# A routed-expert layer on one core: a gather of its own for the first expert, and the other rows gathered span by span in a branch of the expert loop

**Trace summary.** One profiled execution on the slowest core, in us unless ns is written; L12 is line 12 of the kernel. 1 busy time (PEld: TensorE's weight loads), 2 busy tenths in 40 slices (PEclk: granted clock), 3 DMA queues, 4 the chain that ended last, 5 costly groups with the idle time before them and its releaser, 6 DMA issues.

```text
span 1724.8 us, 27198 instructions
## 1 busy us (share of the span) xinstructions
PE 1529.9 (89%) x10129; PEld 877.2 (51%) x10130; DVE 764.1 (44%) x1563; ACT 367.2 (21%) x755; POOL 110.6 (6%) x203
## 2 busy tenths in 40 slices
PE   5997999998899999587999898998998998998985
PEld 3775676876566776375444343343343443434343
DVE  2455333344640001664546446265364463545456
ACT  2225112111232000222212122022121121212113
POOL 2111120301002400100000000000000000000000
PEclk8998999998999999788999999999999999999998
DMA  9525314241167234166999999999999999999994
GB/s 338 191 85 190 120 46 151 98 142 66 49 211 251 98 112 181 49 272 236 417 377 426 426 424 426 426 424 426 422 426 424 393 426 425 425 425 426 424 426 174
DMA packets 115091, 494.70 MB, mean 287 GB/s; under 512 B 9947, under 2 KB 27548, under 8 KB 65831
## 3 DMA queue, kind: packets, MB, share of 16 engines
q1 hardware_dynamic: 113426, 493.64, 71.7%
q10 hardware_dynamic: 1608, 0.28, 0.1%
HBM read 487.45 MB, written 6.43 MB: 286 GB/s over the span
## 4 chain that ended last, share of the span: by engine, by line
PE 38%; DMA 9%; DVE 7%; issue 3%; ACT 2%; DVEq 1%; ACTq 0%; SPq 0%
PE ps_moe L2018 26%; DMA ext<-in_w_gate 5%; PE ps_moe L1995 5%; DMA ring<-in_w_down 3%; PE ps_moe L1652 2%; DVE hid L2246 2%; PE ps_moe L2078 2%; DVE h2h L2212 1%; PE ps_moe L2038 1%; PE ps_moe L1964 1%; PE ps_moe L2034 1%; DVE hid L2249 1%; PE ps_moe L2069 1%; DVE work L2221 0%; ACT h2h L1917 0%
## 5 line engine op out<-in xcount | busy, mean ns | idle before, releaser
L761 PE MATMUL ps_mix<-hT,ring 128*128 128x320 f32 x896 | 259.7, 446 | 9.5 <-ACT cbuf L661 6.7
L761 PEld LDWEIGHTS ps_mix<-hT,ring 128*128 128x128 f32 x896 | 172.6, 196 | 85.7 <-issue 12.2
L2018 PE MATMUL ps_moe<-ring,hT_moe 128*64 128x512 f32 x672 | 158.0, 629 | 3.1 <-ACT hT_moe L1934 3.1
L2018 PE MATMUL ps_moe<-ext,xg 128*64 128x512 f32 x672 | 150.3, 604 | 4.0 <-issue 2.9
L2018 PE MATMUL ps_moe<-ring,xg 128*64 128x512 f32 x672 | 147.1, 594 | 0.0
L2246 DVE TENSOR_SCALAR hid<-ps_moe 128x256 f32<-128x256 f32 (+1 forms) x96 | 48.7, 508 | 141.3 <-PE ps_moe L1964 109.6
L2018 PEld LDWEIGHTS ps_moe<-ring,hT_moe 128*64 128x64 f32 x672 | 53.5, 146 | 100.0 <-issue 99.6
L1995 PE MATMUL ps_moe<-ring,hT_moe 128*32 128x256 f32 x1216 | 79.6, 404 | 25.3 <-DMA ring<-in_w_down 19.0
L2018 PEld LDWEIGHTS ps_moe<-ext,xg 128*64 128x64 f32 x672 | 48.3, 140 | 96.2 <-issue 94.3
L2221 DVE TENSOR_TENSOR work<-work,ps_moe 128x640 f32<-128x640 f32 x124 | 96.0, 814 | 1.1
L2018 PEld LDWEIGHTS ps_moe<-ring,xg 128*64 128x64 f32 x672 | 47.1, 137 | 91.0 <-issue 91.0
(11 more groups left out here) (410 smaller groups left out, 2092.7 us busy)
## 6 DMA issues: line engine op xcount, KB each, us to landing
ext<-in_w_gate SPq DMA_DIRECT2D x128, 1024.0 KB, 16.8
ring<-in_w_up SPq DMA_DIRECT2D x128, 1024.0 KB, 17.3
ring<-in_w_down SPq DMA_DIRECT2D x128, 1024.0 KB, 15.6
ring<-in_w_in SPq DMA_DIRECT2D x18, 2048.0 KB, 7.9
ring<-in_w_ada SPq DMA_DIRECT2D x12, 2048.0 KB, 8.9
ext<-in_state_gdn_rec SPq DMA_DIRECT2D x8, 512.0 KB, 6.0
out_rec_sample<-ext SPq DMA_DIRECT2D x8, 512.0 KB, 6.0
ring<-in_w_branch_b SPq DMA_DIRECT2D x2, 2048.0 KB, 8.0
```

Of the source, the lines that this page charges most:

```text
L761: last = nc.tensor.matmul(out, ring[:, place(i), k, P * j:P * j + P], rhs[:, k, :], start=k == 0, stop=k == NC - 1)
L2018: ends = [nc.tensor.matmul(ps[MID * a:MID * a + MID, bank + blk, :], lhs(blk, c), w[:, k, HALF * a:HALF * a + HALF], start=c == 0 and not ...
```

**Starting point.**

| what | value |
|---|---|
| median of 3 runs | 1725.32 us |
| the profiled execution's own time | 1726.82 us |
| its span in the profile | 1724.8 us |
| mean granted TensorE clock | 0.948 of full |
| TensorE busy | 1529.9 us, 89% |
| VectorE busy | 764.1 us, 44% |
| ScalarE busy | 367.2 us, 21% |
| GpSimd busy | 110.6 us, 6% |
| read from HBM | 487.45 MB, 286 GB/s over the span |

**Reference program.**

```python
h2 = rms_norm(x, norm2_w) * (1 + sc2) + sh2
ffn = moe_ffn(h2.reshape(Bn * T, D), w_router, b_router, w_gate, b_gate, w_up, b_up, w_down, b_down)
x = x + g2 * ffn.reshape(Bn, T, D)

def moe_ffn(xf, ...):                      # xf: (320 tokens, 1024)
    logits = xf @ w_router + b_router
    top_val, top_idx = lax.top_k(logits, 4)
    top_w = jax.nn.softmax(top_val, axis=-1)
    ...                                    # rows sorted by expert
    gate = jnp.minimum(xb @ w_gate[e] + b_gate[e], 7.0)
    up = jnp.clip(xb @ w_up[e] + b_up[e], -7.0, 7.0)
    glu = gate * jax.nn.sigmoid(1.702 * gate)
    out = ((up + 1.0) * glu) @ w_down[e] + b_down[e]
    ...                                    # out * top_w, added back to its token
```

**Change tried.** Expert 0 gets a gather of its own: a selection matrix of 128 columns, made from the ranks of column 0 alone, and five products a chunk in place of six (the remainder of the third, 64-row tile lies in the lower half of that tile of `h2h`). Its result goes straight to `xg`. The rows of expert 0 are placed last in the 1280 positions, and positions follow the seats. Expert 0 starts on a semaphore of its own; all engines wait for the seat tables after it. Span 0 is gathered in expert 0 between its up and down products, span i (1 to 4) at the end of seat i, in a branch of the loop. VectorE builds the matrix of span 0, GpSimd those of spans 1 to 4. The seats are dealt anew.

```diff
-                gather_groups(pe, 0, 2)
-                pe.wait_ge(seat_s, SEAT0 + 1)
-                nc.tensor.matmul(ps[:, 7, 0:3 * E], ones[0:E, :], wt[0:E].rearrange("p a e -> p (a e)"),
-                                 start=True, stop=True).then_inc(rank_t, 1)
+                pe.wait_ge(spot_s, 1)
+                for x in range(2):
+                    for c in range(4 * x, 4 * x + 4):
+                        last = gather_chunk(ps[:, x, CAP * (c % 4):CAP * (c % 4) + CAP], c, S_own)
                     last.then_inc(gath_t, 1)
+                    if x == 0:
+                        pe.wait_ge(seat_s, SEAT0 + 2)
+                        nc.tensor.matmul(ps[:, SEAT_BANK, 0:3 * E], ones[0:E, :], table, start=True, stop=True).then_inc(rank_t, 1)
+                pe.wait_ge(seat_s, SEAT0 + 3)
+                nc.tensor.matmul(ps[:, BEGIN_BANK, 0:E], ones[0:E, :], later, start=True, stop=True).then_inc(rank_t, 1)
+
+            def gather_chunk(out, c, S):
+                parts = [(h2h, 0), (h2l, 0), (h2h, 1), (h2l, 1), (h2h, 2)]
+                for k, (rows, tau) in enumerate(parts):
+                    last = nc.tensor.matmul(out, r(adjacent(rows[:, tau, :], c)), r(S[tau]), start=k == 0, stop=k == len(parts) - 1)
+                return last
+
+            def gather_span(pe, i):
+
+                if isinstance(i, int):
+                    pe.wait_ge(gate_s, i + 1)
+                else:
+                    pe.wait_ge(hT_s, 3 * i + 3)
+                pe.wait_ge(spot_s, i + 2)
+                for x in range(2):
+                    for c in range(4 * x, 4 * x + 4):
+                        last = gather_chunk(group_banks(x, i)[:, c % 4, :], c, S_span)
+                    last.then_inc(gath_t, 1)
+                if not isinstance(i, int):
+                    pe.wait_ge(gath_s, 2 * i + OWN_GROUPS + 1)
...
+                left(0)
                 dve.wait_ge(rank_t, 1)
...
+                link(nc.vector.scalar_tensor_tensor(out=spot0[:], in0=ranks[:, :, 0], scalar=-FAR, in1=sel[:, :, 0], op0=ALU.add, op1=ALU.mult))
+                dve.wait_ge(pk, 1)
+                for tau in range(NTILE):
+                    ins = nc.vector.tensor_scalar(r(S_own[tau]), iota[:, 0:CAP], spot0[:, tau:tau + 1], FAR, ALU.subtract, ALU.is_equal)
+                ins.then_inc(spot_s, 1)
+                left(1)
+                left(2)
...
+                build_first_span(dve)
+                dve.wait_ge(seat_s, SEAT0 + 4)
...
+            def build_span(pool, i):
...
                 for tau in range(NTILE):
+                    equal(r(S_span[tau]), tau, 0)
+                for k in range(1, TOPK):
+                    for tau in range(NTILE):
+                        ins = equal(other[tau], tau, k)
...
+                    for tau in range(NTILE):
+                        ins = nc.gpsimd.tensor_tensor(r(S_span[tau]), S_span[tau], other[tau], ALU.add)
...
             def over_passes(eng, body, prologue, epilogue):
 
+                prologue(0)
+                body(0, 0, 0, True)
+                eng.wait_ge(seat_s, SEAT0 + 4)
                 most = eng.value_load(count[0:1, E:E + 1], min_val=0, max_val=T)
-                prologue(0)
-                run_pass(eng, 0, body)
+                run_rest(eng, 0, body)
...
                     by_width(mine, b, up)
+                    if first_of_pass and b == 0:
+                        gather_span(pe, 0)
...
                     by_width(mine, b, down)
-                    if first_of_pass and b == 0:
-                        pe.wait_ge(hT_s, 3)
-                        gather_groups(pe, 2, GROUPS)
-                        pe.wait_ge(gath_s, GROUPS)
-                        by_width(mine, b, lambda blocks: turn_put(i, blocks))
+                    if b == 0 and not first_of_pass:
+                        with pe.If(e < NSPAN):
+                            gather_span(pe, i)
...
-SEATING = ((0, 1, 1, 31), (3, 4, 6, 0), (26, 3, 2, 6), (5, 4, 5, 8), (4, 4, 6, 13), (6, 4, 5, 19), (1, 1, 2, 24), (27, 1, 2, 26),
-           (30, 1, 2, 28), (25, 1, 1, 30))
+SEATING = ((0, 1, 1, 31), (1, 1, 4, 24), (5, 7, 4, 0), (8, 7, 4, 4), (10, 7, 3, 8), (6, 7, 4, 11), (9, 7, 3, 15), (7, 7, 4, 18),
+           (11, 7, 2, 22), (25, 1, 1, 28), (30, 1, 2, 29))
```

More of the change, by code:

```diff
@@ L164, in build @@
         with ExitStack() as under:
-            sb("under_spans", [P, NC * T], under)
-            spans = sb("spans", [P, 2, NTILE, SPAN], under)
-        work = sb("work", [P, 7264])
+            sb("under_put", [P, 6656], under)
+            put = sb("put", [P, 2, T], under)
+        work = sb("work", [P, 7296])
         ext = sb("ext", [P, 4, 2, D])
@@ L1491, in _, with experts @@
         nc.vector.reciprocal(rstd[:], rstd[:]).then_inc(rs_s, 1)
-def experts(nc, t, sb, sem, ring, ext, ident, ones, causal, vecs, adaT, x2T, yacc, brow, rstd, wr, br, order, norm, raw_full, load_piece, spans):
+def experts(nc, t, sb, sem, ring, ext, ident, ones, causal, vecs, adaT, x2T, yacc, brow, rstd, wr, br, order, norm, raw_full, load_piece, put):
     n2w = vecs[:, 8:16]
@@ L1502, in experts @@
     first = sb("first", [P, PASSES, E + 1], dt=I32)
+    with ExitStack() as under:
+        sb("under_matrix", [P, 4 * (NPOS + CAP) + NPOS - SPAN], under)
+        matrix = sb("matrix", [P, 2 * (NPOS + CAP) + SPAN], under)
     xs = sb("xs", [P, NC, NPOS + CAP])
@@ L1518, in experts @@
             h2T = room[:, 0:NC * T].rearrange("p (c t) -> p c t", c=NC)
-            lrow = room[:, 3200:3520]
+            lrow = room[:, 3600:3600 + 3 * P]
             gw = room[:, 3520:3592].rearrange("p (c s) -> p c s", c=NC)
@@ L1541, in experts @@
             spots = sb("spots", [P, NSPAN, NTILE, TOPK], st)
+            spot0 = sb("spot0", [P, NTILE], st)
+            small = lambda k, n=E: room[0:E, 6000 + E * k:6000 + E * k + n]
+            key, ahead, at_seat, cnt_own, seat_own, later, seat_no = (small(k) for k in range(7))
+            table = small(7, 3 * E)
+            seat_upto, seat_begin = (room[:, 6000 + E * k:6000 + E * k + E] for k in (10, 11))
+            strict2 = room[0:64, 7860:7988]
+            gate = sb("gate", [P, 2, HALF], st)
+            S_own, S_span = ([matrix[:, (NPOS + CAP) * tau:(NPOS + CAP) * tau + n] for tau in range(NTILE)] for n in (CAP, SPAN))
+            xg = sb("xg", [P, NC, CAP], st)
             cnt = side[1][:, 152:184]
-            upto = side[0][:, 192:224]
-            begin = side[1][:, 184:217]
             zero = side[0][:, 224:256]
@@ L1554, in experts, with group_banks @@
             seat_s, SEAT0 = exp_s, 1
[L1555 to L1559, removed]
+            GROUPS, OWN_GROUPS = 2 * NSPAN, 2
+            IN_BRANCH = 'taken only where the loop count is below NSPAN'
+            SEAT_BANK, BEGIN_BANK = 6, 4
+            BUILD0 = 9 * 16 + NC
+            built_s = hm_s
+            def group_banks(x, i):
+                k = (0, 6 if isinstance(i, int) else 2)[x]
+                return ps[:, k:k + 2, :].rearrange("p a (c n) -> p (a c) n", n=SPAN)
             def route_pool(pool):
@@ L1705, in route_vector, with left @@
                 nc.vector.tensor_tensor(sel[:], gt[:], eq[:], ALU.add).then_inc(sel_s, 1)
-                for tau, (t0, n) in enumerate(TILE):
+                def left(tau):
+                    t0, n = TILE[tau]
+                    to = h2l[:, tau, :] if n == P else h2h[n:2 * n, tau, :]
                     dve.wait_ge(hr_s, tau + 1)
-                    nc.vector.tensor_tensor(r(h2l[0:n, tau, :]).rearrange("p (a b) -> p a b", a=2), ps[0:n, 2 * tau:2 * tau + 2, :],
+                    nc.vector.tensor_tensor(r(to).rearrange("p (a b) -> p a b", a=2), ps[0:n, 2 * tau:2 * tau + 2, :],
@@ L1716, in route_vector @@
[L1716 to L1720, removed]
+                ranks = ps[:, 7, 0:NTILE * E].rearrange("p (a e) -> p a e", a=NTILE)
@@ new lines, in route_vector @@
+                link(nc.vector.memset(mine[0:1, 1:2], -FAR))
+                link(nc.vector.tensor_scalar(ahead, key, mine[:, 1:2], None, ALU.is_gt))
+                link(nc.vector.tensor_reduce(mine[:, 2:3], ahead, AX.X, ALU.add))
+                link(nc.vector.tensor_scalar(at_seat, seat[:], mine[:, 2:3], None, ALU.is_equal))
+                nc.vector.tensor_scalar(table[:, 0:E], at_seat, mine[:, 0:1], None, ALU.mult)
+                nc.vector.tensor_scalar(table[:, E:2 * E], at_seat, self_no[:], None, ALU.mult)
@@ new lines, in route_vector @@
+                nc.vector.tensor_copy(seat_begin[:, 0:1], seat_upto[:, E - 1:E])
+                link(nc.vector.tensor_tensor(seat_begin[:, 1:E], seat_upto[:, 1:E], ps[:, SEAT_BANK, 1:E], ALU.subtract))
+                for b in range(PASSES):
+                    nc.vector.memset(first[:, b, E:E + 1], NPOS)
+                    ins = nc.vector.tensor_scalar(first[:, b, 0:E], seat_begin[:], float(CAP * b), float(NPOS), ALU.add, ALU.min)
+                ins.then_inc(seat_s, 1)
+                dve.wait_ge(exp_s, 1)
@@ new lines, in route_vector @@
```

(72 more changed lines are left out.)

190 lines of the change are left out of this document (79 added, 111 removed).

**Predicted.** The prediction took the kernel to be bound by its weight stream from 795 us on. The stream resuming 27 us sooner, less 1 us for the branch and small stalls, gave 26 us: 1699 us, range 1690 to 1712.

**After the run.** Faster: a run takes 0.58% less time than it did.

The changed kernel takes 1716.84 us (median of 20 runs, 1711.85 to 1727.82), the kernel before 1727.23 us in the same 20 rounds. The ratio is 0.9942, with a 95% interval of 0.9929 to 0.9955: faster by 10.4 us, where 26 were forecast.

The account below looks back on a forecast made before the run.

Parts of the forecast that it names:

- That the stream starts sooner and no longer pauses in expert 0: Expert 0: first three weight pieces 11 us earlier, the 17 us pause gone, stream resuming near 768 us, not 795: 27 us.
- Expert 0's rows at 732 us, 11 us sooner: Start of expert 0: no wait for the span matrix, 128 columns gathered, not 256; rows ready about 732 us, not 743.
- That the gathers fit beside 29.6 us of transfers in light seats: Seats 1 to 4: light experts leave TensorE room for the other four gathers beside 29.6 us of transfer each.
- That GpSimd has time for each matrix: Seats 1 to 4: GpSimd has 30 us to build each span's matrix.
- That the kernel is bound by the stream from there on: From 795 us: DMA engines fully busy with weights at 421 to 426 GB/s, TensorE busy 91%; 29.6 us per expert.
- That 1 us covers the rest: Whole kernel: 1 us taken off the 27 us gain for the branch and small stalls.
- The way named to the other side, heavier seats closer together: New seats plus gathers: TensorE falls behind the stream, eight heavy experts each cost 4 us of pause; end at 1732 us.

**Why the prediction was wrong.**

The experts run one after another, and each place in that order is called a seat; the selector of a seat is the small VectorE step with which its expert begins.

**The main cause.** The kernel gained 10.4 us and not 26 because the four gathers that were taken out of expert 0 still cost time where they went, at the ends of seats 1 to 4. With these gathers, their copies and their selection matrices left out, the kernel took 1704.9 us instead of 1716.8 us: they cost 12 us. With the matrices alone left out it took 1715.3 us, so most of this is the gathers on TensorE with ScalarE's copies. In seats 1 to 4 TensorE had 15.2 us of waits for weights to give, and the gathers with what came along took 26.5 us.

**That the stream starts sooner and no longer pauses in expert 0: right.** It was forecast to resume near 768 us, 27 us sooner. It resumed at 768.5 us instead of 793.8 us. The profiled execution came to this section 4.2 us late, so by the section's own time it resumed 29.5 us sooner; that the clock time agrees so closely is in part chance. From the selector of expert 0 to that of the next expert it took 20.1 us instead of 48.3 us.

**Expert 0's rows at 732 us, 11 us sooner: wrong in size, small in effect.** Its own gather began only at 729.4 us, as VectorE first had to write the remainders of the second and third tile, and ran at half clock, granted 0.50, to 739 us. Measured from the start of the section, expert 0's first product began 7.7 us sooner (740.25 less 709.79 against 743.77 less 705.59), not 11.

**That the gathers fit beside 29.6 us of transfers in light seats: this is the step that failed.** The forecast put the four gathers at nothing, since a light expert was taken to leave TensorE room beside its transfers. Room is time in which TensorE waits for weights. With the gathers left out it waited for weights 15.2 us in the four seats together: the stream had begun seat 1's weights 24 us before TensorE turned to that seat, and from there to the first heavy product it took 104.7 us, not the 118 us of four experts' transfers. The gathers used up all of that room, as no wait for weights is left in these seats, and needed more. They took 22.6 us of TensorE, 7.3 us of it for the last one, which ran in large part at half clock (granted 0.50 from 874 to 878 us). Beside them TensorE waited 8.3 us longer for VectorE; with GpSimd's matrices left out that was 3.0 us. In sum TensorE was busy 16.1 us longer in this stretch, as its other products took less time (mean granted clock 0.90, not 0.85), and waited 10.4 us longer for other things than weights: 26.5 us more against 15.2 us of room. So TensorE reached the first heavy expert's product 11.1 us later than without them. That GpSimd has time for each matrix was right: the gathers waited 0.5 us for them in all.

Nor did the first light seat take the 17 to 20 us of most light experts. TensorE in seat 1 of the changed kernel, by its timeline, and the issue of this seat's up weights:

```profile
779.75 5.87 PE L2065 MATMUL ps_moe<-ring,xg 128*32 128x256 f32 x64 [4.06 <-issue]
...
787.79 1.06 PE L2065 MATMUL ps_moe<-ring,hT_moe 128*32 128x256 f32 x12 [0.34 <-ACT hT_moe L2000]
791.61 4.63 PE L2065 MATMUL ps_moe<-ring,hT_moe 128*32 128x256 f32 x52 [2.77 <-issue]
```

```profile
748.34 3.31 SPq L217 DMA_DIRECT2D ring<-in_w_up  x4
```

The waits of 4.06 and 2.77 us, ahead of the up product and inside the down product, are not for these weights: the up pieces landed a median of 13.3 us after their issue, by some 765 us, and the down pieces, issued from 763.1 us, 8.9 us after theirs. The profile shows nothing that they wait for, and they stand there without the gathers too (3.84 and 2.49 us). In seats 2 to 4 no wait without a named cause is over 0.8 us. Their cause is open.

**That the kernel is bound by the stream from there on: half true.** The stream was full in nearly every stretch, but TensorE had almost no room left beside it. In the kernel before TensorE was busy 91 of 100 us (900 to 1000 us), and the other 9% were read as room. From the selector of seat 1 to the product with the last weights, some 906 us, it waited for weights only 20.5 us, nearly all in down products (in all, times, longest):

```profile
PE ps_moe L1995 <- DMA ring<-in_w_down: 19.0, 17, 1.4
```

It waited 42.4 us for VectorE, in places where the gathers were not put. So TensorE could make up little: of the 11.1 us of lag 8.2 were left at the end. As weight pieces are only requested once TensorE is done with the old ones, the lag comes back as a pause of the stream, 9.7 us from 910 to 940 us. The Trainium skill, Perfetto Trace Analysis, Identifying the Most-Contended Engine, says that the matmul busy share is not a good measure of how close TensorE is to its roofline, as pipelined instructions look smaller in the trace. The trace agrees with the caution, at 91% busy and 20.5 us of room, though what it shows as the reason are the waits for other engines.

**That 1 us covers the rest: too little.** The change also moved the gate weight buffer by 128 bytes, and the stream fell from 425 to 422 GB/s. With the buffer moved on by 384 bytes more it was 425 again, and the kernel took 1713.5 us: worth some 3 us, and that is not clear of noise.

**The way named to the other side, heavier seats closer together:** in the kernel before, the new seats alone changed the time by a ratio of 1.0016 (0.9997 to 1.0035), 3 us and not the 32 us of that case. In the changed kernel they help, if anything: with the old seats in their place it took 1722.2 us. The pauses came, but mainly from the gathers.

**The sum.** 26 us were forecast. The gathers took back 12, give or take 4, and the rate some 3. The other way, the last steps of the program took 2.6 to 4.9 us less in the profiles with the changed code than in those without it, which nobody had forecast. So a few us more were lost elsewhere than the 12 and 3, and the runs do not resolve them. With the gathers left out and the old seats kept, the kernel took 1703.6 us, 24 us under the kernel before in its rounds (1727.75 us): near the forecast's figure, but with these last steps in it, and at the price of the work that the forecast had counted as free.

**What to carry to other kernels.**

Where a stream of transfers and an engine that consumes it each need almost the whole time, the idle share of the engine is not the room for more work. Add up its waits for the stream over the stretch where the work is to go, and set that sum beside the work: here 15.2 us of waits stood against four gathers of 22.6 us and 8.3 us of new waiting for VectorE. Waits for other engines stay unless the work is put into them, and more work can add to them. A lag then lasts until the next stretch in which the engine waits for the stream. And when a buffer's size changes, look at where the buffers behind it have gone, and at the rate into them.

**What the runs showed of the hardware.**

The rate of a stream into SBUF depended on the place of its destination by a small amount: 425 GB/s with the gate weight buffer at the old place, 422 GB/s in the steady stretches of every kernel with it 128 bytes further on, and 425 GB/s with it 512 bytes further on. From 1050 to 1200 us the median 8 KB transfer took 309 ns in both kernels at the old place, 312 to 313 ns in the six with the buffer 128 bytes further on, and 309 ns in the one with it 512 bytes further on. The Trainium skill, DMA: Bandwidth & Descriptors, How a descriptor splits into AXI transactions, says that a read which does not start on a 256-byte boundary fetches from the boundary below it. The three places are told apart by a distance of 128 bytes and not by one of 512, which does not contradict such a grid, but the runs show only the rates, for writes into SBUF, and not the split.

GpSimd's steps beside VectorE lengthened some of VectorE's and not others. The groups of two steps on `hid` in the stretch of seats 1 to 4 (764 to 880 us), with count, busy us, mean ns, idle time before them, in the changed kernel and then with the gathers and the building left out:

```profile
L2322 DVE SCALAR_TENSOR_TENSOR hid<-hid,gate 128x256 f32<-128x256 f32 x8 | 4.6, 578 | 0.3
L2319 DVE TENSOR_SCALAR hid<-ps_moe 128x256 f32<-128x256 f32 x8 | 3.3, 418 | 11.2 <-PE ps_moe L2046 11.2
```

```profile
L2315 DVE SCALAR_TENSOR_TENSOR hid<-hid,gate 128x256 f32<-128x256 f32 x8 | 3.4, 425 | 0.3
L2312 DVE TENSOR_SCALAR hid<-ps_moe 128x256 f32<-128x256 f32 x8 | 3.4, 421 | 21.0 <-PE ps_moe L2042 21.0
```

The step with two inputs in SBUF took a mean of 578 and not 425 ns, the one that reads PSUM 418 and 421 ns. With only the building left out the first took 425 ns too, so it is GpSimd's building and not the gathers that lengthened it. Which of GpSimd's steps stands beside it matters. Of the eight instances in the changed kernel, five began while GpSimd was adding two matrices in SBUF (TENSOR_TENSOR `matrix<-matrix,xs`), and they took 0.87, 0.50, 0.83, 0.50 and 0.65 us. The other three began while it was idle or in its comparison (TENSOR_SCALAR `xs<-iota,spots`), and took 0.42 us each:

```profile
865.38 0.65 DVE L2322 SCALAR_TENSOR_TENSOR hid<-hid,gate 128x256 f32<-128x256 f32 x1
866.39 0.42 DVE L2322 SCALAR_TENSOR_TENSOR hid<-hid,gate 128x256 f32<-128x256 f32 x1
```

```profile
863.64 2.10 POOL L1844 TENSOR_TENSOR matrix<-matrix,xs 128x256 fp32r<-128x256 f32 x3
865.84 3.09 POOL L1833 TENSOR_SCALAR xs<-iota,spots 128x256 f32<-128x256 f32 x3
```

The Trainium skill, GPSIMD Engine Reference, Specifications, says that GpSimd shares its SBUF interfaces with VectorE, with contention for VectorE instructions of two SBUF inputs; the rows of the two groups agree, for one of GpSimd's two kinds of step.
